# Expert retrieval of a streaming encoder step: tiles 2 to 4 as dense products over all 16384 experts, instead of gathered rows

## The chip, the cores and the metric

The kernel runs on one core of a Trainium2 chip. The metric is the device time of one execution in microseconds; the profile's span, from the first instruction to the last, is a little shorter. Engine names are those of the profile: PE is TensorE, DVE VectorE, ACT ScalarE, POOL GpSimd, SP SyncE.

## What is computed

One layer of an encoder on 16 meta tokens and 512 prompt tokens, and on 64 sample tokens with a cache: RMSNorm, one combined projection, two head groups (attention with forget gates; a gated recurrence evaluated in chunks), an output projection and a residual. Then, for every token, PEER retrieval: 8 heads each score 128 first and 128 second sub-keys, take the best 16 of each, and of the 256 sums the best 16. An expert is a pair (a, b) of sub-keys, so there are 128 x 128 = 16384, each with one row of 1024 in `expert_u` and one in `expert_v`. All is float32.

```python
        top_s, top_j = lax.top_k(cand, PEER_TOPK)
        eidx = jnp.take_along_axis(cidx, top_j, axis=-1)
        gate = jax.nn.softmax(top_s.astype(jnp.float32), axis=-1).astype(xb.dtype)
        act = jax.nn.gelu(jnp.einsum('thkd,td->thk', expert_u[eidx], xb), approximate=False)
        return jnp.einsum('thk,thkd->td', gate * act, expert_v[eidx])
```

Each token so has 128 experts out of 16384. A residual and a last RMSNorm follow.

## The kernel before

The tokens lie in five tiles. Tile 0 holds the 64 sample and the 16 meta tokens (only the samples go through the experts, folded into 64 columns of indices for 128 partitions); tiles 1 to 4 hold 128 prompt tokens each. All engines run hand-written streams with semaphores. First come the projections; those of tiles 1 to 4 are cut into items that fill gaps in tile 0's stage. Then, tile after tile: the attention head by head (scores L1026, exponentials L756, transposes L1037, values L1045), the recurrence (L1073 to L1128), the output projection (transposes L1137, products L1147 with `w_out` in a ring), the second norm (L1472 to L1477), its transpose (L1154), the query projection in two halves of 1024 columns (L1169), its transpose (L1176), the sub-key scores (L1185), and the sort of the best 16 (`sixteen`, L1490 to L1502, up to the indices at L1540 and the gates at L1544), which VectorE does while TensorE goes on to the next tile.

An expert column is one gather: POOL (`gather`, L503 to L505) fetches 128 rows of 4 KB, one per token, by indirect DMA into a ring slot. A key row becomes one dot product on VectorE (`dot`, L1309 to L1311); ScalarE takes the gelu of a tile's dots, VectorE multiplies by the gates (`weights`). A value row is added either on TensorE (`weighted`, L946 to L949: ScalarE makes a diagonal of the weights at L729, and two products of 512 columns add the row into PSUM) or, in the late loop, on VectorE (L1580).

`PLACES` (L81) says how many dots of the tile before and how many values of the tile before that stand at each place of a tile's stage; a plan made from it gives the order on POOL, VectorE, ScalarE and TensorE alike:

```python
PLACES = [("start", 9, 4)] + [(f"head{h}", 6, 2) for h in range(HEADS)] + [
    ("levels", 4, 8), ("masks", 8, 3), ("gram1", 0, 2), ("gram2", 0, 2),
    ("norm", 6, 6), ("out", 11, 0), ("rows", SLOTS, 14), ("top", 0, 34)]
```

"start" is before the first head, "levels" to "norm" are in the recurrence, "out" is before the output projection, "rows" after it, "top" at the sort. Tile 0 has 64 columns, the others 128. The key ring has five slots, the value ring four. Of the values, 64, 96, 96 and 32 of tiles 0 to 3 are added early, at these places; the other 288, and tile 4's 128 dots, are left for the late loop after tile 4's sort, in which POOL gathers into ten slots for TensorE, six for VectorE and four for keys.

## Time and profile before

| | us |
|---|---|
| Runs | 2479.1, 2481.89, 2489.37 |
| Median | 2481.89 |
| Span of the profiled execution | 2471.6 |
| PE busy | 1772.0 (72%) |
| DVE busy | 1439.0 (58%) |
| POOL busy | 1385.1 (56%) |
| ACT busy | 393.7 (16%) |

The profiled execution's device time is not listed by itself; its span lies 10.3 us under the median of the runs. DMA moved 705.84 MB, a mean of 286 GB/s. A busy share is a mean over stages with different limits, so the stages are to be read one by one. An engine's busy time counts neither its waits nor the issue of its DMAs; a busy PE need not be at its full rate.

### The profile page before, as it was taken

Reading aid. Unit: us, or ns where it says so; the run is one execution under the profiler, and the core shown is the slowest. Engines: PE = TensorE matmul, PEld = TensorE weight load, DVE = VectorE, ACT = ScalarE, POOL = GpSimd, SP = SyncE. Lnnn points to the kernel's source line nnn. Section 1 sums busy time; section 2 is a strip of 40 time slices with the busy share of each in tenths; the row PEclk is TensorE's granted clock in tenths of the full one; section 3 lists DMA queues with packets and bytes.
Section 4 is the critical chain, followed back from the end, with each engine's and each line's share of the span. In section 5 each row is a group of like instructions: output and inputs, shape, how many; then the busy total and the mean of one; then the engine's idle time right before and its main releaser. Section 6 shows DMA issues by size and latency. Waiting matters only on the chain.

```text
span 2471.6 us, 16009 instructions
## 1 busy us (share of the span) xinstructions
PE 1772.0 (72%) x4768; PEld 800.5 (32%) x4768; DVE 1439.0 (58%) x2873; ACT 393.7 (16%) x873; POOL 1385.1 (56%) x1197
## 2 busy tenths in 40 slices
PE   5899967346865766876777886777797556566886
PEld 2444433133422422323332433332342112222332
DVE  3335230785777756846765667665582666656544
ACT  2122211111211210211211221211121110000210
POOL 3012100344577667468756557756746577777775
PEclk8789988557986889987889997888999788878899
DMA  9211343457789899789989879889979899999997
GB/s 304 76 52 52 136 152 143 155 207 254 269 278 338 286 341 332 253 291 324 332 336 376 283 262 359 313 326 343 336 246 372 318 357 378 376 361 411 409 382 303
DMA packets 198074, 705.84 MB, mean 286 GB/s; under 512 B 22400, under 2 KB 24656, under 8 KB 195824
## 3 DMA queue, kind: packets, MB, share of 16 engines
q0 software_dynamic: 171552, 629.78, 69.6%
q1 hardware_dynamic: 26448, 75.18, 8.5%
q8 instruction: 34, 0.56, 0.1%
q14 instruction: 40, 0.33, 0.0%
HBM read 688.40 MB, written 16.19 MB: 285 GB/s over the span
## 4 chain that ended last, share of the span: by engine, by line
POOL 26%; PE 23%; DMA 20%; issue 9%; DVE 9%; ACT 3%; DVEq 0%; ACTq 0%; POOLq 0%
POOL arena L505 26%; DMA arena<-peer_expert_v,idx_all 11%; PE PD L949 10%; DMA arena<-peer_expert_u,idx_all 7%; PE PD L884 4%; DVE arena L1311 2%; PE PB L1147 2%; DMA lev<-w_out 2%; PE PC L949 1%; DVE w L1432 1%; PE PC L1045 1%; PE PB L1169 1%; PE PA L1185 1%; ACT L647 1%; DVE w L1430 1%
## 5 line engine op out<-in xcount | busy, mean ns | idle before, releaser
L1311 DVE SCALAR_TENSOR_TENSOR arena<-arena,h 128x1024 f32<-128x1024 f32 x576 | 699.0, 1223 | 381.1 <-DMA arena<-peer_expert_u,idx_all 378.0
L505 POOL DMA_INDIRECT arena<-peer_expert_u,idx_all x576 | 683.4, 1186 | 397.2 <-issue 164.0
L505 POOL DMA_INDIRECT arena<-peer_expert_v,idx_all x576 | 644.5, 1119 | 352.8 <-PE PD L949 213.9
L949 PE MATMUL PD<-arena,diag_v 128*128 128x512 f32 x1152 | 612.7, 680 | 225.8 <-ACT diag_v L729 129.8
L949 PEld LDWEIGHTS PD<-arena,diag_v 128*128 128x128 f32 x1152 | 233.4, 215 | 571.0 <-issue 306.8
L949 PE MATMUL PC<-arena,act 128*128 128x512 f32 x360 | 202.1, 710 | 119.0 <-DMA arena<-peer_expert_v,idx_all 80.2
L949 PE MATMUL PD<-arena,act 128*128 128x512 f32 x360 | 199.2, 698 | 81.2 <-DMA arena<-peer_expert_v,idx_all 79.5
L1580 DVE SCALAR_TENSOR_TENSOR lev<-arena,dots_all,lev 128x1024 f32<-128x1024 f32 x108 | 138.7, 1285 | 131.1 <-DMA arena<-peer_expert_v,idx_all 104.8
L884 PE MATMUL PD<-arena 128*128 128x512 f32 x384 | 174.3, 608 | 0.0
L729 ACT ACTIVATE diag_v<-consts,dots_all 128x128 f32<-128x128 f32 x288 | 107.3, 396 | 319.9 <-PE PD L949 306.6
L949 PEld LDWEIGHTS PC<-arena,act 128*128 128x128 f32 x360 | 75.5, 223 | 245.5 <-issue 190.2
L949 PEld LDWEIGHTS PD<-arena,act 128*128 128x128 f32 x360 | 72.2, 215 | 207.9 <-issue 201.7
L884 PEld LDWEIGHTS PD<-arena 128*128 128x128 f32 x384 | 72.7, 194 | 85.3 <-issue 84.3
L872 ACT ACTIVATE act<-consts,dots_all 128x128 f32<-128x128 f32 x180 | 54.1, 387 | 258.0 <-PE PD L949 132.4
L1147 PE MATMUL PB<-lev,rows_t 128*128 128x512 f32 x160 | 84.8, 685 | 12.6 <-DMA lev<-w_out 6.9
L1169 PE MATMUL PB<-arena,rows_t 128*128 128x512 f32 (+1 forms) x160 | 73.9, 622 | 5.6 <-ACT rows_t L819 5.6
L756 ACT ACTIVATE w<-PA,small 64x576 f32<-64x576 f32 (+5 forms) x48 | 25.3, 528 | 321.5 <-DVE small L1367 318.8
L646 ACT ACTIVATE small<-small 128x1 f32<-128x1 f32 (+1 forms) x17 | 3.5, 204 | 421.1 <-DVE small L1225 421.1
L1169 PE MATMUL PC<-arena,rows_t 128*128 128x512 f32 (+1 forms) x160 | 69.5, 592 | 0.0
L539 POOL TENSOR_TENSOR diag_v<-diag_v,small 128x32 f32<-128x32 f32 x1 | 0.2, 246 | 113.6 <-ACT diag_v L690 113.6
L1045 PE MATMUL PC<-v_pr,w 128*128 128x64 f32 (+2 forms) x240 | 44.2, 312 | 24.5 <-ACT w L774 24.5
L1364 DVE TENSOR_TENSOR PA<-PA,consts 128x128 f32<-128x128 f32 (+4 forms) x56 | 13.9, 249 | 74.0 <-PE PA L1026 73.8
(260 smaller groups left out, 1679.9 us busy)
## 6 DMA issues: line engine op xcount, KB each, us to landing
lev<-w_out SPq DMA_DIRECT2D x40, 512.0 KB, 7.8
arena<-w_in SPq DMA_DIRECT2D x8, 2048.0 KB, 14.5
arena<-peer_expert_u,idx_all POOLq DMA_INDIRECT x576, 6.1
arena<-peer_expert_v,idx_all POOLq DMA_INDIRECT x576, 6.2
arena<-w_in POOLq DMA_DIRECT2D x4, 2048.0 KB, 8.6
arena<-peer_w_query POOLq DMA_DIRECT2D x8, 1024.0 KB, 8.2
act<-staged SPq DMA_DIRECT2D x4, 1796.0 KB, 7.2
staged<-arena POOLq DMA_DIRECT2D x7, 1024.0 KB, 11.5
```

The costliest lines, as they stand in the source:

```text
L505: pool.indirect_dma_start(slot, None, table[0], bass.IndirectOffsetOnAxis(ap=idx_all[:, k:k + 1], axis=0)).then_inc(arrived, 16)
L647: eng.activation(rstd[:, 0:n], rstd[:, 0:n], ACT.Exp, scale=-0.5).then_inc(root_ready, 1)
L729: eng.activation(diag_v[:, (n % RING_V) * P:(n % RING_V + 1) * P], base, ACT.Copy, scale=dots_all[:, k:k + 1]).then_inc(vdiag_done, 1)
L756: eng.activation(w1[0:m, D * (a % 2):D * (a % 2) + n], score_psum(a, n)[0:m, :], ACT.Exp, bias=negmax[0:m, h:h + 1], accum_out=psums[0:m, ...
L872: eng.activation(act[:, place:place + P], ident, ACT.Copy, scale=dots_all[:, bass.ds(at, 1)]).then_inc(diag_done, 1)
L884: last = pe.matmul(out, x[:, c * P:(c + 1) * P], weights[:, c, :], start=(c == 0), stop=(c == DC - 1))
L949: ins = pe.matmul(psum[:, half * 512:(half + 1) * 512], diag, value[:, half * 512:(half + 1) * 512], start=first, stop=last)
L1045: last = pe.matmul(PC[0:m, h * HD:(h + 1) * HD], w2[0:k, at:at + m], value_rows(t, q0, i, k, h // (HEADS // KV_HEADS)), start=(i == 0), st ...
L1147: last = pe.matmul(PB[:, half * 512:(half + 1) * 512], rows_t[:, c * P:(c + 1) * P], w_out_sb[:, slot, half * 512:(half + 1) * 512], start ...
L1169: last = pe.matmul(psum[0:nq, half * 512:half * 512 + 512], rows_t[:, c * P:c * P + nq], w_query_sb[:, c, first:first + 512], start=(c == ...
L1311: eng.scalar_tensor_tensor(out=slot, in0=slot, scalar=1.0, in1=h2[:, :], op0=ALU.mult, op1=ALU.mult, accum_out=out).then_inc(free, 1)
L1580: eng.scalar_tensor_tensor(out=x1, in0=ring_d[:, i, :], scalar=dots_all[:, bass.ds(at, 1)], in1=x1, op0=ALU.mult, op1=ALU.add).then_inc(d_ ...
```

## The change

Tiles 0 and 1 still gather. The 64 dots of tile 0 stay in tile 1's stage, and its 64 values are added at the same places as before; the 128 dots of tile 1 are spread over the stages of tiles 2 to 4 (42, 43 and 43), and its 128 values are gathered during the last stage and added by VectorE. The key ring has four slots, the value ring three.

For tiles 2 to 4 (384 tokens) the sort's results (a, b and the gate of each of 128 slots) are transposed. For each token, VectorE makes two 128 x 128 matrices (slot by a, times the gate; slot by b), and one product on TensorE scatters the gates into a 128 x 128 matrix over all experts. Four tokens make a unit: eight one-hot operations, four products, one eviction on ScalarE into a staging buffer. Every four units ScalarE stores the buffer (1 MB) to DRAM. The units of tile 2 stand in tile 3's stage, those of tile 3 in tile 4's, at places given by `UNITS_MADE` and `UNITS_USED`; those of tile 4 come after its sort. Then a dense loop of 128 chunks, one for each second sub-key b: SP loads 128 rows of the transposed `expert_u` (laid out on the host) and 128 rows of `expert_v`; TensorE makes the dots of 128 experts with 384 tokens (eight products of 384 columns); ScalarE takes the gelu; VectorE multiplies by the gates, loaded for eight chunks at a time; TensorE adds the values into PSUM (three tiles, two products of 512 columns each), two chunks behind. The late loop is gone.

```diff
-RING_U, RING_V, RING_L = 5, 4, 4
-EARLY = [64, 96, 96, 32]
...
+GATHERED = 2
+DENSE = TILES - GATHERED
+DT = DENSE * P
+CHUNKS = NKEY
+GROUPS = S_GROUPS + T_GROUPS
+RING_U, RING_V = 4, 3
 WO_RING = 5
-KEYS_FROM = 2
...
+UNIT, BLOCK = 4, 16
+UNITS = P // UNIT
+BLOCKS = P // BLOCK
+RING_O = RING_V
+G_CHUNKS = 8
+RING_UT, RING_VT, RING_W = 6, 6, 4
+LAG = 2
+V1_FROM, END_0 = 10, 60
...
+UNITS_MADE = [(f"head{h}", 2) for h in range(HEADS)] + [
+    ("levels", 2), ("masks", 3), ("norm", 2), ("out", 1), ("rows", 8)]
+UNITS_USED = [(f"head{h}", 2) for h in range(1, HEADS)] + [
+    ("levels", 2), ("masks", 2), ("gram1", 3), ("rows", 3), ("pq0", 4), ("pq1", 4)]
...
+        def dot_columns(t):
+            if t < 2:
+                return columns_of(0) if t else range(0)
+            cols, n = columns_of(1), TILES - 2
+            return cols[len(cols) * (t - 2) // n:len(cols) * (t - 1) // n]
...
+            for i in range(RING_UT):
+                load_chunk_u(i)
+            for i in range(RING_VT):
+                load_chunk_v(i)
...
+            sp.wait_ge(ps_done, TILES)
+            sp.wait_ge(idxt_done, DENSE)
+            sp.wait_ge(gates_saved, 16 * DENSE * BLOCKS)
+            load_gates(0)
+            load_gates(1)
+            for i in range(CHUNKS):
+                if i + RING_UT < CHUNKS:
+                    sp.wait_ge(dense_done, i + 1)
+                    load_chunk_u(i + RING_UT)
+                if i >= LAG and i - LAG + RING_VT < CHUNKS:
+                    sp.wait_ge(y_added, i - LAG + 1)
+                    load_chunk_v(i - LAG + RING_VT)
+                if i % G_CHUNKS == G_CHUNKS - 1 and i // G_CHUNKS + 2 < CHUNKS // G_CHUNKS:
+                    sp.wait_ge(w_ready, i + 1)
+                    load_gates(i // G_CHUNKS + 2)
+                if i == END_0 + 2:
+                    sp.wait_ge(y_ready, 1)
...
-            beside = list(columns_of(TILES - 1))
-            m = 0
-            for t, group in late:
-                for n in range(late_before[t], late_before[t] + late_groups(t)):
-                    for j in range(GROUP):
-                        k = (group + n - late_before[t]) * GROUP + j
-                        if j in DVE_SLOTS:
-                            i = DVE_SLOTS.index(j)
-                            gather(k, peer_expert_v, ring_d[:, i, :], d_free, ND * n + i + 1, d_in[i])
-                        else:
-                            i = PE_SLOTS.index(j)
...
+            pool.wait_ge(u_free, RING_U + len(columns_of(0)) + SLOTS)
+            for m, k in enumerate(columns_of(1)):
+                gather(k, peer_expert_v, ring_u[:, m % RING_U, :], v1_added, m - RING_U + 1, u_in[m % RING_U])
...
+            def evacuate_units(units):
+                for n in units:
+                    eng.wait_ge(unit_done, n + 1)
+                    per_block = BLOCK // UNIT
+                    if n % per_block == 0 and n:
+                        eng.wait_ge(gates_saved, 16 * (n // per_block))
+                    at = n % per_block * UNIT
+                    eng.activation(stage[:, :, at:at + UNIT].rearrange("p b t -> p t b"),
+                                   PD[:, n % 2 * 512:n % 2 * 512 + 512].rearrange("p (t b) -> p t b", t=UNIT),
+                                   ACT.Copy).then_inc(unit_evac, 1)
+                    if n % per_block == per_block - 1:
+                        eng.wait_ge(unit_evac, n + 1)
+                        eng.dma_start(gates_dram[n // per_block], stage).then_inc(gates_saved, 16)
...
+            turned_indices(TILES - 1)
+            evacuate_units(last_units)
+            for i in range(CHUNKS):
+                eng.wait_ge(dense_done, i + 1)
+                if i >= RING_W:
+                    eng.wait_ge(y_added, i - RING_W + 1)
+                eng.activation(ring_w[:, i % RING_W, :], PD[:, i % 2 * 512:i % 2 * 512 + DT],
+                               ACT.Gelu).then_inc(gelu_dense, 1)
+                if i == END_0:
...
+            def scatter_units(units):
+                for n in units:
+                    pe.wait_ge(onehot_ready, n + 1)
+                    if n % UNITS < 2:
+                        pe.wait_ge(idxt_evac, n // UNITS + 1)
+                    if n >= 2:
+                        pe.wait_ge(unit_evac, n - 1)
+                    first, second = unit_operands(n)
+                    for j in range(UNIT):
+                        at = n % 2 * 512 + j * P
+                        last = pe.matmul(PD[:, at:at + P], first[:, j], second[:, j], start=True, stop=True)
+                    last.then_inc(unit_done, 1)
...
+                    scatter_units(used.get((t, f"pq{n}"), ()))
...
-            with pe.Fori(0, late_total // 2) as pair:
-                for half in range(2):
...
+            turn_indices(TILES - 1)
+            scatter_units(last_units)
+            def dense_dots(i):
+                pe.wait_ge(ut_in[i % RING_UT], 16 * (i // RING_UT + 1))
+                if i >= 2:
+                    pe.wait_ge(gelu_dense, i - 1)
+                for c in range(DC):
+                    last = pe.matmul(PD[:, i % 2 * 512:i % 2 * 512 + DT], ring_ut[:, i % RING_UT, c, :],
+                                     h2t_all[:, c, :], start=(c == 0), stop=(c == DC - 1))
+                last.then_inc(dense_done, 1)
+            def dense_values(i):
+                pe.wait_ge(w_ready, i + 1)
+                pe.wait_ge(vt_in[i % RING_VT], 16 * (i // RING_VT + 1))
+                for z, psum in enumerate((PA, PB, PC)):
+                    last = weighted(psum, ring_w[:, i % RING_W, z * P:(z + 1) * P], ring_vt[:, i % RING_VT, :],
+                                    i == 0, i == CHUNKS - 1)
+                last.then_inc(y_added, 1)
+            pe.wait_ge(unit_evac, DENSE * UNITS)
+            pe.wait_ge(h2t_in, 16 * (DENSE - 1))
+            pe.wait_ge(h2t_kept, 1)
+            pe.wait_ge(ps_read, TILES)
             pe.wait_ge(qt_evac, 2 * TILES)
-            with pe.Fori(0, late_total // 2) as pair:
-                for half in range(2):
...
+            for i in range(CHUNKS + LAG):
+                if i < CHUNKS:
+                    dense_dots(i)
+                if i >= LAG:
+                    dense_values(i - LAG)
...
+            def one_hots(units):
+                iota = consts[:, C_IOTA:C_IOTA + NKEY]
+                for n in units:
+                    z = n // UNITS
+                    eng.wait_ge(idxt_evac, z + 1)
+                    if n < RING_O:
+                        eng.wait_ge(v_free, RING_V + len(value_order))
+                    else:
+                        eng.wait_ge(unit_done, n - RING_O + 1)
+                    first, second = unit_operands(n)
+                    for j in range(UNIT):
+                        row = z * 3 * P + n % UNITS * UNIT + j
+                        a, b, gate = (turned_idx[:, row + c * P:row + c * P + 1] for c in range(3))
+                        eng.tensor_scalar(first[:, j], iota, a, gate, ALU.is_equal, ALU.mult)
+                        last = eng.tensor_scalar(second[:, j], iota, b, None, ALU.is_equal)
+                    last.then_inc(onehot_ready, 1)
...
+            def chunk_weights(i):
+                eng.wait_ge(gelu_dense, i + 1)
+                g, b = i // G_CHUNKS, i % G_CHUNKS
+                if b == 0:
+                    eng.wait_ge(g_in[g % 2], 16 * (g // 2 + 1))
+                w = ring_w[:, i % RING_W, :].rearrange("p (k t) -> p k t", t=BLOCK)
+                eng.tensor_tensor(w, w, ring_g[g % 2][:, :, b, :], ALU.mult).then_inc(w_ready, 1)
...
+            one_hots(last_units)
+            taken = 0
+            for i in range(CHUNKS):
+                chunk_weights(i)
+                goal = SLOTS * (i - V1_FROM + 1) // (CHUNKS - V1_FROM) if i >= V1_FROM else 0
+                for m in range(taken, goal):
+                    add_value(m)
+                taken = goal
...
+            eng.wait_ge(y_added, CHUNKS)
+            for t in range(1, TILES):
+                x1 = x1_end[t]
+                if t >= GATHERED:
+                    link(eng.tensor_tensor(x1, x1, (PA, PB, PC)[t - GATHERED][:, :], ALU.add))
+                link(eng.tensor_tensor_reduce(rows_t[:, :], x1, x1, 1.0, 0.0, ALU.mult, ALU.add, ss[:, t - 1:t]))
+            inverse_root(TILES - 1, D)
+            for t in range(1, TILES):
+                eng.scalar_tensor_tensor(out=x1_end[t], in0=x1_end[t], scalar=rstd[:, t - 1:t], in1=rows[:, :],
                                          op0=ALU.mult, op1=ALU.mult).then_inc(y_ready, 1)
```

## Rows read from the trace of the kernel before

**Rows 1.** Windows by stage: us, busy us (instructions) of PE, PEld, DVE, ACT, POOL, PEclk, DMA share, GB/s.
```profile
439.00:642.00 203.00, 103.89 (x369) 62.08 (x370) 147.22 (x336) 29.75 (x57) 90.45 (x68) 0.66 0.62 219
642.00:999.00 357.00, 236.98 (x652) 112.76 (x651) 252.30 (x561) 56.47 (x123) 233.23 (x192) 0.81 0.87 307
999.00:1399.00 400.00, 301.92 (x822) 139.23 (x822) 253.39 (x561) 69.81 (x155) 266.50 (x224) 0.88 0.88 318
1399.00:1797.00 398.00, 303.13 (x852) 141.76 (x850) 256.26 (x572) 71.76 (x156) 262.07 (x224) 0.88 0.88 319
1863.00:2472.00 609.00, 400.87 (x720) 147.70 (x720) 336.61 (x430) 70.27 (x203) 441.82 (x412) 0.85 0.96 369
```

**Rows 2.** Groups by line: busy us, mean ns of one | idle before, releasers.
```profile
L505 POOL DMA_INDIRECT arena<-peer_expert_u,idx_all x576 | 683.4, 1186 | 397.2 <-issue 164.0 <-DVE arena L1311 137.7 <-DVE idx_all L1540 95.4
L1311 DVE SCALAR_TENSOR_TENSOR arena<-arena,h 128x1024 f32<-128x1024 f32 x576 | 699.0, 1223 | 381.1 <-DMA arena<-peer_expert_u,idx_all 378.0
L949 PE MATMUL PD<-arena,diag_v 128*128 128x512 f32 x1152 | 612.7, 680 | 225.8 <-ACT diag_v L729 129.8 <-DMA arena<-peer_expert_v,idx_all 94.9
```

**Rows 3.** Timeline of PE: start, us; query projection of tile 3, then values.
```profile
1357.82 14.00 PE L1169 MATMUL PB<-arena,rows_t 128*128 128x512 f32 x32 [1.11 <-ACT rows_t L819]
1371.66 13.90 PE L1169 MATMUL PC<-arena,rows_t 128*128 128x512 f32 x32
...
1797.31 8.82 PE L949 MATMUL PD<-arena,diag_v 128*128 128x512 f32 x20 [0.91 <-ACT diag_v L729]
...
2297.02 20.02 PE L949 MATMUL PC<-arena,act 128*128 128x512 f32 x40 [10.92 <-ACT act L872]
```

**Rows 4.** Windows of two of those stretches, columns as in rows 1.
```profile
2297.00:2317.00 20.00, 19.98 (x41) 8.77 (x42) 7.41 (x6) 5.52 (x19) 15.55 (x15) 0.87 1.03 411
...
1357.80:1385.60 27.80, 27.78 (x66) 12.42 (x67) 20.84 (x34) 1.02 (x1) 21.54 (x18) 1.00 0.90 302
```

**Rows 5.** Chain of waits in tile 1's stage: start, us, what.
```profile
504.82 0.30 issue
...
519.31 1.81 PE PA L1073 x8
...
571.32 1.98 PE PA L1137 x8
...
591.76 1.23 DVE w L1472
...
641.24 1.80 PE PB L1185 x16
```

**Rows 6.** Timeline of DVE and PE, tiles 1 and 2: start, us, what.
```profile
471.87 1.30 PE L1026 MATMUL PA<-k_pr,qa 128*128 128x144 f32 x4 [14.33 <-ACT qa L742]
...
643.21 1.67 DVE L1490 MAX8 lev<-PA 128x8 f32<-128x128 f32 x8
...
696.14 0.23 DVE L1540 CAST idx_all<-lev 128x128 int32<-128x128 f32 x1
...
698.11 0.60 PE L981 MATMUL PB<-consts,act 128*64 128x128 f32 x4
...
712.65 0.62 PE L1026 MATMUL PA<-k_pr,qa 128*128 128x272 f32 x2
...
899.42 1.13 PE L1147 MATMUL PB<-lev,rows_t 128*128 128x512 f32 x2 [0.53 <-DMA lev<-w_out]
...
943.84 1.04 PE L1154 MATMUL PA<-consts,rows 128*128 128x128 f32 x8
```

**Rows 7.** DMA issues by line: count, KB of one, median us from issue to landing.
```profile
arena<-peer_expert_u,idx_all POOLq DMA_INDIRECT x576, 6.1
...
staged<-arena POOLq DMA_DIRECT2D x7, 1024.0 KB, 11.5
...
y_dram<-rows_t SPq DMA_DIRECT2D x4, 512.0 KB, 2.8
```

**Rows 8.** Lines 1523 and 705: duration of one in ns, least, median, most.
```profile
L1523 DVE TENSOR_SCALAR lev<-lev x5: 188/219/220, 458.2 to 1834.0; 128x128 uint32<-128x128 uint32 x4, 128x64 uint32<-128x64 uint32 x1
...
L705 ACT ACTIVATE arena<-PD x20: 597/597/598, 146.6 to 356.2; 128x512 f32<-128x512 f32 x20
```

More of the change, by code:

```diff
@@ L326, in early_columns @@
         def early_columns(t):
[L327 to L328 removed]
+            return columns_of(t) if t == 0 else range(0)
         def columns_of(t):
@@ L348, in build @@
                     n_values = min(FIRST_TOP, len(early))
-                if place == "rows" or place == "top" and t == TILES - 1:
+                if place == "rows":
                     n_values = len(early) - values_taken
@@ L356, in build, with unit_operands @@
         value_rank = {k: i for i, k in enumerate(value_order)}
-        def late_groups(t):
-            return T_GROUPS - len(early_columns(t)) // GROUP
-        late = [(t, S_GROUPS + T_GROUPS * t - late_groups(t)) for t in range(1, TILES)]
-        late_total = sum(late_groups(t) for t in range(1, TILES))
-        late_before = {t: sum(late_groups(i) for i in range(1, t)) for t in range(1, TILES)}
+        made, used = {}, {}
+        for t in range(GATHERED + 1, TILES):
+            first = (t - 1 - GATHERED) * UNITS
+            for places, at in ((made, UNITS_MADE), (used, UNITS_USED)):
+                n = first
+                for place, count in at:
+                    places[t, place] = range(n, n + count)
+                    n += count
+                assert n == first + UNITS
+        last_units = range((DENSE - 1) * UNITS, DENSE * UNITS)
+        def unit_operands(n):
+            both = ring_v[:, n % RING_O, :].rearrange("p (o t k) -> p o t k", o=2, t=UNIT)
+            return both[:, 0], both[:, 1]
         def score_psum(a, n):
@@ L599, in _ @@
                     of_keys, of_values, tile = plan[t, place]
-                    if of_keys and of_keys[0] == columns_of(t - 1)[0]:
-                        pool.wait_ge(chosen, t)
+                    for tile in range(GATHERED):
+                        if of_keys and of_keys[0] == columns_of(tile)[0]:
+                            pool.wait_ge(chosen, tile + 1)
                     for i in range(max(len(of_keys), len(of_values))):
@@ L786, in _ @@
                             diagonals(t, f"head{h}")
+                            evacuate_units(used.get((t, f"head{h}"), ()))
                         item_evacs(t, ("head", "meta")[n_q] + str(h))
@@ L1060, in _ @@
                             early_values(t, f"head{h}")
+                            scatter_units(used.get((t, f"head{h}"), ()))
                         project_items(t, ("head", "meta")[n_q] + str(h))
@@ L1151, in _ @@
                 early_values(t, "rows")
+                scatter_units(used.get((t, "rows"), ()))
                 pe.wait_ge(h2_ready, t + 1)
@@ L1316, in some_dots @@
                 for k in plan[t, place][0]:
-                    if k == columns_of(t - 1)[0]:
-                        eng.wait_ge(h2_copied, t)
-                        if t == 1:
+                    for tile in range(GATHERED):
+                        if k == columns_of(tile)[0]:
+                            eng.wait_ge(h2_copied, tile + 1)
                             eng.wait_ge(h2_doubled, 16)
@@ L1371, in _ @@
                             some_dots(t, f"head{h}")
+                            one_hots(made.get((t, f"head{h}"), ()))
                         item_sigmoids(t, ("head", "meta")[n_q] + str(h))
@@ L1445, in _ @@
                 some_dots(t, "norm")
+                one_hots(made.get((t, "norm"), ()))
                 item_sigmoids(t, "norm")
@@ L1462, in _ @@
                 some_dots(t, "out")
+                one_hots(made.get((t, "out"), ()))
                 item_sigmoids(t, "out")
@@ L1479, in _ @@
                 some_dots(t, "rows")
+                one_hots(made.get((t, "rows"), ()))
                 eng.wait_ge(ps_done, t + 1)
@@ new lines, in add_value @@
+            def add_value(m):
+                if m == 0:
+                    eng.wait_ge(x1_in, 16 * (TILES - 1))
+                    eng.wait_ge(wgt_done, 2)
+                else:
+                    eng.wait_ge(v1_added, m)
+                k = columns_of(1)[m]
+                n = len(columns_of(0)) + SLOTS + m
+                eng.wait_ge(u_in[m % RING_U], 16 * (n // RING_U + 1))
+                eng.scalar_tensor_tensor(out=x1_end[1], in0=ring_u[:, m % RING_U, :], scalar=dots_all[:, k:k + 1],
+                                         in1=x1_end[1], op0=ALU.mult, op1=ALU.add).then_inc(v1_added, 1)
@@ new lines, in _ @@
+            one_hots(last_units)
[6 more added lines that the diff above has]
+                taken = goal
+                if i == END_0:
+                    x1 = x1_end[0]
+                    eng.wait_ge(first_end_in, 32)
+                    link(eng.tensor_tensor(x1, x1, rows_t[:, :], ALU.add))
+                    eng.wait_ge(final_gain_in, 16)
+                    mean_square(x1, rows_t[:, :])
+                    eng.scalar_tensor_tensor(out=x1, in0=x1, scalar=rstd[:, 0:1], in1=rows[:, :],
+                                             op0=ALU.mult, op1=ALU.mult).then_inc(y_ready, 1)
```

305 lines of the change are left out of this document (141 added, 164 removed).

## The prediction

> **What bounds the kernel now.** I read the windows by stage first [rows 1]. Tile 0 ends at 439 us. Tile 1's stage, which has 64 gathers, takes 203 us at a DMA share of 0.62; tiles 2 to 4 take 357, 400 and 398 us at 0.87 to 0.88, and the late loop, which adds the values that were left, takes 609 us at 0.96 and 369 GB/s, with TensorE busy for 401 of them; the sort of tile 4 lies between, from 1797 to 1863. So from tile 2 on the gathers set the pace. The groups by line [rows 2] say how many: 576 gathers of each table, and a dot of 1.22 us for each key gather (1.31 with its accumulator read). TensorE has time to spare there, and that is what the change means to use. What its time costs is the next thing to read. The 288 early values of 1024 columns each appear as 1152 matmuls of 512 columns: an fp32 product is two records. The query projection shows two halves of 16 products each, 32 records, 27.74 us from the first to the end of the last [rows 3], at a granted clock of 1.00, the 2.4 GHz level [rows 4]. So one fp32 product of 512 columns costs **0.866 us**, with its weight load hidden.
>
> **The change, part by part.** The sum runs along the span of the profiled execution, 2471.6 us; the median of the runs, 2481.89, is 10.3 us above it, and I add that at the end.
>
> **Tile 0** stays: 439 us.
>
> **Tile 1** keeps its 64 dots, but the key ring has 4 slots instead of 5. A slot's cycle is 0.30 of issue [rows 5], 6.1 to landing [rows 7] and 1.31 for the dot: 7.7 us, 1.54 per gather with five slots (about what the queue itself needs: 0.30 + 1.19 [rows 2]), 1.93 with four. Some 42 of the dots stand in stretches with nothing else to do: 42 x 0.33 = 14. Stage: **217 us** instead of 203.
>
> **Tile 2** (before: 357) loses 86 of 128 dots. It opens with the sort of tile 1, 53 us, beside which TensorE adds 27 values of tile 0; both ended together [rows 6] (643.21 to 696.14 and to 698.11), at 2.03 per value. With three value slots instead of four a value takes (0.3 + 6.1 + 1.7) / 3 = 2.7, so 73 us and TensorE is late. Then 16 to the first score (14.5 before [rows 6], and a little for the slower ring). Heads: tile 1 took 47.4 us with three gathers a head [rows 5, 6] (scores from 471.87, recurrence from 519.31), 5.9 each; two gathers need at least 3.0; I take 4.4, 35 in all. The recurrence stays near tile 1's 52 us [rows 5] (519.31 to 571.32), with 13 values: 55. Output projection 20 [rows 5] (571.32 to 591.76). Then TensorE waits for 14 values that the queue interleaves with dots, 43 us before [rows 6] (899.42 + 1.13 to 943.84), 45 now, and 37 for the query path. **281 us.**
>
> **Tiles 3 and 4** (400 and 398) lose 85 dots and all their values each, and get 32 units: eight one-hot operations of 128 columns on VectorE, four 128-column products, one eviction, and a 1 MB store for every four units. One such VectorE operation alone is 0.219 us [rows 8]; in a row its end overlaps the next, so I take 0.16, 1.3 per unit (0.22 is the upper bound, 1.75 per unit). The VectorE page of the Trainium skill (VectorE: DVE Perf Modes, section on the TRN2 errata) states 58 cycles and half a cycle per fp32 element for such an operation, an estimate of 0.127 us and 1.0 per unit; the row beside it is longer, and by the page the sum would be some 13 us lower. Eight products take 1.80 us [rows 5], so a unit's four take 0.9, and its eviction 0.6 [rows 8]. Heads: two dots 2.6, two units 2.6, and the 2.0 that tile 1 has beside its dots: 7.2 x 8 = 58 in tile 3, 64 in tile 4 with its wider scores. Sort and start 59, recurrence 54, projection 20. The last part gets a new chain: norm 7, sixteen dots 28 (four ready, twelve at 1.93), and only then VectorE makes the units that TensorE wants between the halves of the query projection: 5 + 1, the second half 14, the last four units 4, keys 9: 68. **259 and 266 us.** The stores and their waits are on ScalarE, with the exponentials queued behind; one stage buffer takes the next unit only when the last store has landed. A 512 KB store landed after 2.8 us and a 1 MB one, in a busier stretch, after 11.5 [rows 7]; I take about 5, nearly hidden by two heads.
>
> **After tile 4**: sort 55. The last 32 units have no cover: per four, store 5, eviction 2.6, issue 0.4, **70 us** with the first four (115 with stores of 11.5; 42 if VectorE alone set it).
>
> **The dense stage**: 128 chunks, each with eight products of 384 columns and six of 512, that is 12 products of 512: 1536 x 0.866 = 1330. The load of weights under a 384-column product has 0.32 us per record and is taken as hidden. Each chunk reads 1 MB of experts, 0.2 MB of gates and, for most, one 0.5 MB gather, 1.7 MB in 10.4 us, 167 GB/s where the late loop moves 369. ScalarE's gelu and VectorE's mask and value addition are under 3 us a chunk, and the two chunks of lag cover them. The prefetch begins under tile 4; the first gates come after the last store, some 10 us partly beside the first three chunks' dots. **1340 us.** It replaces the late loop's 609.
>
> **The end**: three additions, four sums of squares and four scalings at about the dot's 1.22 [rows 2], one root on two engines (some 6), and a 512 KB store of 2.8 [rows 7] with its wait: 24 us.
>
> Sum: 439 + 217 + 281 + 259 + 266 + 55 + 70 + 1340 + 24 = 2951, and 10.3 for the median: **2960 us**, 19% slower. The change cuts 768 gathers, 403 MB, and writes and reads 184 MB for the dense way. That is less DMA, but about 380 us saved before the late loop stands against 730 more in it.
>
> **The rivals.** A. *TensorE is twice as cheap as I count*, the one on the other side: if a record were a whole product, the dense stage would be 1536 x 0.434 = 667, and the time 2298, faster. It decides at 862 us for the stage, 6.7 per chunk. Against it: 32 records for the 16 products of each query half, and four for each value. TensorE: Matmul & The Clock Gate of the Trainium skill (Part 1) goes further that way: N cycles of 2.4 GHz and 2.5 ns from one matmul to the next, measured on bf16, an estimate of 332 us for the stage; these rows are fp32 and show four times that. Chance 0.03, 0.01 of it for a stage that ends near 862.
> B. *The store chain on ScalarE*: with 11.5 us per store the last units take 45 more, and in each of tiles 3 and 4 about seven waits of up to 6 us delay the exponentials: 3005 to 3090. For it: a single stage buffer, in-order ScalarE. Against: DMA is far emptier than when that row was measured. 0.20.
> C. *The clock is not full in the dense stage*: twenty busy microseconds of the late loop were granted 0.87 [rows 4] and ten values took 20.0 us [rows 3], 1.0 per product, so 1537 and 3167 in all. Against: that stretch begins after a wait, and the clock was at 1.00 wherever TensorE had just been busy. 0.05.
> D. *The front shrinks further*: tiles 2 to 4 at tile 1's 203 and 25 for their full sort, 228 each, 122 less: 2838. 0.08.
>
> **How the numbers follow.** My forecast has 0.64. It alone spans 2880 to 3060: 80 less if heads and sorts go toward D, 25 more if a record costs 0.441 as five values in a row suggest [rows 3] (8.82 for 20 records), the rest from unit and store bounds. The range 2880 to 3080 leaves out A, C, most of D and the top of B, some 0.17. About 0.5% (12 us) is what a measurement of this kernel can tell from no change. Faster by that: 0.02, from A. Within it: 0.01, from A. Slower: 0.97, the forecast with B, C and D.
>
> **What would show it.** Right: 128 chunks of 10.4 us with TensorE busy for over 95% and the clock at 1.00; DMA near 170 GB/s there; 192 gathers of each table; stages of 217, 281, 259, 266. Wrong: a dense chunk below 6.7 us, TensorE waiting there for weights or gates, or stages of tiles 2 to 4 still near 400 us.

## The result, and the profile after

Three runs of the changed kernel took 2973.02, 2977.01 and 2977.52 us. Against 2481.89 us the median is 1.200 times as long (95% interval 1.195 to 1.205): 20% slower, 17 us above the forecast of 2960 us and inside its range. The profiled span is 2975.6 us, 1.9 us below the device time of the same execution (2977.52). The forecast had added 10.3 us to its span of 2951 us, so by the span it missed by 24.6 us.

The windows of the changed kernel by stage: tiles 1 to 4, the last 32 units, the dense stage (columns as in [rows 1]; tile 0 ends at 439.5 us, tile 4's sort lies from 1499.2 to 1554 us, and the end takes the last 20 us).

```profile
439.50:654.40 214.90, 102.40 (x376) 62.73 (x376) 148.26 (x336) 29.75 (x57) 84.89 (x67) 0.68 0.59 204
654.40:956.20 301.80, 231.04 (x657) 106.17 (x656) 148.58 (x389) 54.38 (x120) 115.37 (x107) 0.90 0.64 218
956.20:1228.00 271.80, 140.93 (x683) 98.50 (x683) 205.97 (x645) 61.92 (x87) 55.35 (x43) 0.77 0.43 149
1228.00:1499.20 271.20, 154.45 (x723) 108.82 (x723) 208.53 (x652) 67.81 (x91) 54.63 (x43) 0.73 0.46 159
1554.00:1633.40 79.40, 47.89 (x257) 45.38 (x257) 58.52 (x256) 32.45 (x33) 0.00 (x0) 0.74 0.30 120
1633.40:2955.60 1322.20, 1322.20 (x3584) 681.96 (x3584) 229.89 (x265) 69.67 (x135) 125.56 (x124) 1.00 0.54 166
```

The stages of tiles 2 to 4 fell from 1155 us [rows 1] to 845, as the gathers that set their pace left. But the late loop's 609 us became 79 of units, 1322 of dense products and 20 of closing work. In the last window TensorE is busy in all of the 1322.20 us, at a granted clock of 1.00, and DMA moves 166 GB/s where it moved 369 before: the bound has gone from the DMA queue to TensorE.

| Stage, us of span | forecast | measured |
|---|---|---|
| Tile 0 | 439 | 439.5 |
| Tile 1 | 217 | 214.9 |
| Tile 2 | 281 | 301.8 |
| Tiles 3, 4 | 259, 266 | 271.8, 271.2 |
| Sort of tile 4 | 55 | 54.8 |
| Last 32 units | 70 | 79.4 |
| Dense stage | 1340 | 1322.2 |
| End | 24 | 20.0 |
| Sum | 2951 | 2975.6 |

The groups by line that answer to [rows 2] and [rows 8]: busy us, mean ns of one, idle before and its releasers.

```profile
L1316 PE MATMUL PD<-k_pr,arena 128*128 128x384 f32 x2048 | 683.5, 487 | 1.1 <-ACT arena L808 1.1
...
L1032 PE MATMUL PA<-arena 128*128 128x512 f32 x512 | 240.6, 592 | 0.0
...
L581 POOL DMA_INDIRECT arena<-peer_expert_u,idx_all x192 | 237.3, 1236 | 619.8 <-DVE arena L1440 491.5 <-DVE idx_all L1698 93.3 <-issue 35.0
...
L1474 DVE TENSOR_SCALAR arena<-consts,turned_idx 128x128 f32<-128x128 f32 x384 | 133.0, 347 | 36.3 <-PE PD L1073 34.7 <-ACT turned_idx L798 1.5
...
L808 ACT ACTIVATE arena<-PD 128x512 f32<-128x512 f32 x96 | 95.3, 1053 | 110.1 <-PE PD L1073 64.3 <-DMA gates_dram<-arena 45.6
```

L1316 are the dots, two records for each of 1024 products; in front of them TensorE was idle for 1.1 us in all. L1032 are the values (PB and PC have the same row). 192 gathers of each table are left of 576. L808, the eviction of a unit, is the surprise: 1.053 us for the shape that took 0.597 at L705 [rows 8], and before it 45.6 us of waiting for the store of the gates.

A chunk in the steady state, timeline of PE (start, duration):

```profile
1656.41 5.32 PE L1316 MATMUL PD<-k_pr,arena 128*128 128x384 f32 x16
1661.57 1.88 PE L1032 MATMUL PA<-arena 128*128 128x512 f32 x4
1663.28 1.88 PE L1032 MATMUL PB<-arena 128*128 128x512 f32 x4
1665.00 1.88 PE L1032 MATMUL PC<-arena 128*128 128x512 f32 x4
1666.72 5.32 PE L1316 MATMUL PD<-k_pr,arena 128*128 128x384 f32 x16
```

The starts are 10.31 us apart. The dots take 5.16 of it (0.645 for each product of 384 columns), the values three times 1.72 (0.858 for each of 512). The query projection gave 0.866 [rows 3].

DMA issues of the changed kernel, median us from issue to landing, beside [rows 7]:

```profile
arena<-peer_expert_ut SPq DMA_DIRECT2D x128, 512.0 KB, 3.3
arena<-peer_expert_v SPq DMA_DIRECT2D x128, 512.0 KB, 4.4
gates_dram<-arena ACTq DMA_DIRECT2D x24, 1024.0 KB, 3.9
```

### The profile page after: what moved, and what is told of

The parts are those of the page before. It is cut to its first block, busy times and chain, and to the rows that moved or that the text cites. A ratio compares the mean times of both kernels' runs of the same rounds, so it can differ in the third digit from the quotient of the medians.

```text
span 2975.6 us, 20651 instructions
## 1 busy us (share of the span) xinstructions
PE 2368.3 (80%) x7513; PEld 1278.5 (43%) x7513; DVE 1207.8 (41%) x2979; ACT 398.8 (13%) x673; POOL 493.0 (17%) x429
## 4 chain that ended last, share of the span: by engine, by line
PE 61%; DVE 17%; DMA 8%; ACT 3%; issue 2%; POOL 1%; DVEq 0%; ACTq 0%; POOLq 0%
PE PD L1316 22%; PE PC L1032 7%; PE PB L1032 7%; PE PA L1032 7%; DMA arena<-peer_expert_u,idx_all 4%; PE PD L967 3%; PE PD L1032 3%; DMA arena<-peer_expert_v,idx_all 2%; PE PB L1260 2%; DVE arena L1440 2%; PE PC L1283 2%; DVE arena L1474 2%; PE PD L1073 2%; POOL arena L581 1%; DMA gates_dram<-arena 1%
## 5 line engine op out<-in xcount | busy, mean ns | idle before, releaser
L1316 PE MATMUL PD<-k_pr,arena 128*128 128x384 f32 x2048 | 683.5, 487 | 1.1 <-ACT arena L808 1.1
L1316 PEld LDWEIGHTS PD<-k_pr,arena 128*128 128x128 f32 x2048 | 390.1, 191 | 300.4 <-issue 61.9
L581 POOL DMA_INDIRECT arena<-peer_expert_v,idx_all x192 | 198.5, 1034 | 1482.0 <-DVE w L1727 1301.9
L581 POOL DMA_INDIRECT arena<-peer_expert_u,idx_all x192 | 237.3, 1236 | 619.8 <-DVE arena L1440 491.5
L1440 DVE SCALAR_TENSOR_TENSOR arena<-arena,h 128x1024 f32<-128x1024 f32 x192 | 231.0, 1222 | 94.4 <-DMA arena<-peer_expert_u,idx_all 93.7
L1032 PE MATMUL PB<-arena 128*128 128x512 f32 x512 | 240.6, 592 | 0.0
L1032 PE MATMUL PA<-arena 128*128 128x512 f32 x512 | 240.6, 592 | 0.0
L1032 PE MATMUL PC<-arena 128*128 128x512 f32 x512 | 240.6, 592 | 0.0
L1032 PE MATMUL PD<-arena,diag_v 128*128 128x512 f32 x256 | 143.7, 700 | 61.4 <-DMA arena<-peer_expert_v,idx_all 32.9
L1032 PEld LDWEIGHTS PC<-arena 128*128 128x128 f32 x512 | 97.3, 190 | 122.5 <-issue 122.5
L1032 PEld LDWEIGHTS PB<-arena 128*128 128x128 f32 x512 | 97.3, 190 | 122.5 <-issue 122.5
L1032 PEld LDWEIGHTS PA<-arena 128*128 128x128 f32 x512 | 97.3, 190 | 95.6 <-issue 62.2
L1032 PEld LDWEIGHTS PD<-arena,diag_v 128*128 128x128 f32 x256 | 51.2, 217 | 140.8 <-issue 77.2
L808 ACT ACTIVATE arena<-PD 128x512 f32<-128x512 f32 x96 | 95.3, 1053 | 110.1 <-PE PD L1073 64.3
```

The costliest lines, as they stand in the source:

```text
L581: pool.indirect_dma_start(slot, None, table[0], bass.IndirectOffsetOnAxis(ap=idx_all[:, k:k + 1], axis=0)).then_inc(arrived, 16)
L808: eng.activation(stage[:, :, at:at + UNIT].rearrange("p b t -> p t b"), PD[:, n % 2 * 512:n % 2 * 512 + 512].rearrange("p (t b) -> p t b", ...
L1032: ins = pe.matmul(psum[:, half * 512:(half + 1) * 512], diag, value[:, half * 512:(half + 1) * 512], start=first, stop=last)
L1316: last = pe.matmul(PD[:, i % 2 * 512:i % 2 * 512 + DT], ring_ut[:, i % RING_UT, c, :], h2t_all[:, c, :], start=(c == 0), stop=(c == DC - 1))
L1440: eng.scalar_tensor_tensor(out=slot, in0=slot, scalar=1.0, in1=h2[:, :], op0=ALU.mult, op1=ALU.mult, accum_out=out).then_inc(free, 1)
```

## The experiments

**Is it TensorE's columns, or what feeds it?** Half of the contraction of the dots is left out, loads and all else stay; in a second kernel the loads stay out instead: the experts of all chunks are those of the first six, and tile 1's values are neither gathered nor added.

```diff
-                for c in range(DC):
+                for c in range(DC // 2):
```

> Leaves out half of the contraction of the dense dots (four of eight products per chunk); all loads, gelus, masks and value products stay. If TensorE's columns set the pace of the dense stage, it loses 128 x 4 products of 384 columns at 0.65 us, 331 us: about 2646 us. If loads, weight loads or the waits between the engines set it, the time stays within 30 us of 2977.

```diff
-                if i + RING_UT < CHUNKS:
-                    sp.wait_ge(dense_done, i + 1)
-                    load_chunk_u(i + RING_UT)
...
-            for m, k in enumerate(columns_of(1)):
-                gather(k, peer_expert_v, ring_u[:, m % RING_U, :], v1_added, m - RING_U + 1, u_in[m % RING_U])
...
-                for m in range(taken, goal):
-                    add_value(m)
```

> Leaves out the expert loads after the first six chunks of each table (the rings are read again as they are) and tile 1's 128 value gathers with their additions; every product, gelu and mask stays. If TensorE's columns set the pace of the dense stage, nothing changes there: 2977 us, within 10. If DMA or VectorE takes part in it, the stage (166 GB/s before, some 20 then) shortens by more than 30 us.

Half the dots: 2654.81 us, ratio 1.073 (1.066 to 1.080). Without loads: 2980.84 us, ratio 1.205 (1.197 to 1.213). The windows of the two dense stages, the first kernel's and the second's (columns as above):

```profile
1638.60:2633.00 994.40, 991.90 (x2560) 487.14 (x2560) 229.63 (x265) 69.55 (x135) 125.24 (x124) 1.00 0.72 221
```

```profile
1641.00:2962.00 1321.00, 1319.94 (x3584) 680.88 (x3584) 76.71 (x138) 69.73 (x135) 0.00 (x0) 1.00 0.08 20
```

512 products of 384 columns less took off 1322 - 994 = 328 us, 0.64 each, their price in the timeline. The same DMA bytes in 994 us raise the rate to 221 GB/s and hold nothing up. With the DMA share at 0.08 instead of 0.54 and VectorE's work down to a third, the stage stays as long: all of that is hidden.

**What would turn the sign: the price of a record.** Rival A said that the change wins if the dense stage ends near 862 us. Cheaper products are to be had with bfloat16 operands: POOL loads and converts the chunks, ScalarE makes a bfloat16 copy of the turned tokens, VectorE writes masked weights in bfloat16.

```diff
-                sp.dma_start(ring_ut[:, i % RING_UT], peer_expert_ut[i]).then_inc(ut_in[i % RING_UT], 16)
+                pool.dma_start(ring_ut[:, i % RING_UT], peer_expert_ut[i]).then_inc(ut_in[i % RING_UT], 16)
...
+            eng.activation(h2t_b[:, :, :], h2t_all[:, :, :], ACT.Copy).then_inc(h2t_half, 1)
...
-                eng.tensor_tensor(w, w, ring_g[g % 2][:, :, b, :], ALU.mult).then_inc(w_ready, 1)
+                eng.tensor_tensor(wb, w, ring_g[g % 2][:, :, b, :], ALU.mult).then_inc(w_ready, 1)
```

> The dense products alone get bf16 operands: POOL's queue loads the expert chunks and converts them, ScalarE makes a bf16 copy of the 384 turned tokens, VectorE's mask writes bf16 weights; sums stay fp32. If the four-fold cost of fp32 columns is what the dense way pays, the products fall to about a quarter (1322 to 330 us; the Trainium skill, TensorE: Matmul & The Clock Gate, Part 1, gives 0.216 us for 512 bf16 columns, an estimate of 332) and the stage is then set by DMA, 1.74 MB a chunk at the late loop's 369 GB/s, 4.7 us, 604 in all: about 2260 us, between 2200 and 2400, faster than before. If something else in the loop stands just behind TensorE (the gelu and mask chain, POOL's issue of loads), it stays above 2600.

2225.12 us, ratio 0.899 (0.895 to 0.904): faster than both kernels. A chunk that waits for nothing, timeline of PE:

```profile
1652.39 0.59 PE L1045 MATMUL PA<-arena 128*128 128x512 bf16 x2
1652.82 0.59 PE L1045 MATMUL PB<-arena 128*128 128x512 bf16 x2
1653.26 0.59 PE L1045 MATMUL PC<-arena 128*128 128x512 bf16 x2
1653.69 1.46 PE L1329 MATMUL PD<-arena 128*128 128x384 bf16 x8
1654.99 0.59 PE L1045 MATMUL PA<-arena 128*128 128x512 bf16 x2
```

One record per product, and 2.60 us for the chunk instead of 10.31: a product of 512 columns takes 0.216 us (two in 0.43) against 0.858. TensorE: Matmul & The Clock Gate of the Trainium skill (Part 1) gives 512 / 2.4 GHz + 2.5 ns, an estimate of 0.216; for bfloat16 the trace agrees, and the fp32 rows stand at four times that. So what rival A supposed, that a record is a whole product, holds for bfloat16 operands, at half the price of a record that it reckoned with (0.434). But the stage does not fall to 128 x 2.6 = 333 us; it takes 570. What sets it then is settled by the last experiment.

**Tile 2's heads.** The eight values that stand in tile 2's heads are left out, gathers and products.

```diff
+                if t == 2 and place[0:4] == "head":
+                    of_values = []
```

> Leaves out the eight values of tile 0 that stand in tile 2's heads, one per head, with their gathers. The heads of tile 2 took 59 us where 35 were forecast. If the value itself is the miss (TensorE at its lower clock, in series with the head's chain, about 3.6 us each), the heads fall to some 32 us and the time by 24 to 30, to about 2950. If the dot's gather sets the pace of a head, or the head's own chain does, the time falls by less than 10.

2953.86 us, ratio 1.194 (1.186 to 1.202), a span 23.8 us shorter. This interval overlaps that of the changed kernel, so the traces of the stage decide. The chain of waits through a head of the changed kernel (start, us, what), then of this one:

```profile
750.00 1.03 PE PA L1135 x2
751.05 0.31 DVE PA L1511
751.38 0.45 DVE small L1513
...
753.04 0.30 ACT diag_v L792
753.48 3.75 PE PD L1032 x4
757.23 1.05 PE PC L1154 x6
```

```profile
748.63 1.73 PE PC L1156 x6
750.36 1.03 PE PA L1137 x2
...
751.75 0.45 DVE small L1515
...
753.45 1.73 PE PC L1156 x6
```

In the changed kernel a value stands between a head's softmax and the product with the keys' values. It takes up to 3.75 us at four records: the one at 753.48 us ran at a granted clock of 0.50, the 1.2 GHz level. At 1.00, the 2.4 GHz level, another head's took 1.96. Over all the heads (738.3 to 797.6 us) the granted clock is 0.74. 59.3 us shrink to 37 (735.4 to 772.4): 2.8 for each of the eight values. The edit takes out their gathers too, but in front of these values TensorE waited for ScalarE's diagonals (16.4 us in all) and for no gather. The whole stage of tile 2 is 18 us shorter; what follows the heads takes over 4 us more. Even without values a head takes 4.6 us. That is TensorE, VectorE and ScalarE in turn, with the products at the slow end too (1.73 for six records, 1.02 in others).

**The value ring.** A fourth slot, its place being half of the staging buffer.

```diff
-RING_U, RING_V = 4, 3
+RING_U, RING_V = 4, 4
...
-        stage = arena[:, (2 * DC + RING_U + RING_V) * D:(2 * DC + RING_U + RING_V + 2) * D].rearrange(
+        stage = arena[:, (2 * DC + RING_U + RING_V - 1) * D:(2 * DC + RING_U + RING_V + 1) * D].rearrange(
```

> The ring of value rows gets a fourth slot, as before the change; the place of it is half of the staging buffer, free until tile 3. If the shorter ring costs 27 x (2.7 - 2.0) = 18 us in tile 1's sort, as the prediction has it, tile 1 takes about 197 us instead of 215, tile 2 a few us less, and the kernel 2952 to 2962 us. If the values follow TensorE's own work and the gathers' landing, whatever the ring, nothing changes: 2972 to 2980 us.

2955.8 us, ratio 1.197 (1.192 to 1.201). The expectation put the 18 us into the wrong stage: the sort of tile 1 runs at the start of tile 2's stage, as the prediction has it. Tile 1 did not move (214.4 us); tile 2 fell by 17.2 us, to 284.6, in a kernel whose ratio again overlaps the changed kernel's. The window of its tile 2:

```profile
653.86:938.48 284.62, 223.79 (x656) 105.23 (x656) 148.04 (x389) 53.91 (x120) 117.35 (x106) 0.90 0.66 229
```

TensorE's values there, from 654 to 724 us, in the changed kernel and then in this one:

```profile
L1032 PE MATMUL PD<-arena,diag_v 128*128 128x512 f32 x108 | 53.7, 631 | 15.4 <-DMA arena<-peer_expert_v,idx_all 14.4 <-ACT diag_v L792 0.8
```

```profile
L1032 PE MATMUL PD<-arena,diag_v 128*128 128x512 f32 x116 | 55.8, 630 | 7.6 <-ACT diag_v L792 3.9 <-DMA arena<-peer_expert_v,idx_all 3.5
```

The wait for gathers falls from 14.4 to 3.5 us (the second stretch holds two values more, those before the first head); the 27 values take 53 us, 1.96 each, instead of 68, 2.5 each. These 15 us are what the slot is worth by the trace; the other two lie within what tile 2 differs by between executions (last section).

**The staging buffer and the eviction.** Two edits on the last units. The last eight blocks alternate between two buffers (the second lies in the key ring, which is free by then); and, by itself, the eviction writes one run of 512 values instead of every sixteenth.

```diff
-                    eng.activation(stage[:, :, at:at + UNIT].rearrange("p b t -> p t b"),
+                    eng.activation(stages[odd][:, :, at:at + UNIT].rearrange("p b t -> p t b"),
...
-                        eng.dma_start(gates_dram[n // per_block], stage).then_inc(gates_saved, 16)
+                        eng.dma_start(gates_dram[block_], stages[odd]).then_inc(gates_saved[odd], 16)
```

> The last eight blocks of four units alternate between two staging buffers, so that an eviction no longer waits for the store of the block before. In the changed kernel ScalarE waits 6.15 us in a block for that store to land (from 1592.36 us, where the store is issued, to 1598.48 us), and a block takes 9.5 to 12.2 us where 32 one-hots at 0.23 us take 7.3 us. Theory 1, the staging buffer sets the last units: the stage from 1554 to 1633 us (79.4 us) shrinks to VectorE's 8 x 7.3 = 58 us and what drains behind it, 62 to 68 us, and the kernel takes 2960 to 2967 us. Theory 2, the one-hots set it, as the prediction had it with 1.75 us for a unit: 77 to 80 us as before, and the kernel stays at 2972 to 2980 us.

```diff
-                    eng.activation(stage[:, :, at:at + UNIT].rearrange("p b t -> p t b"),
+                    flat = stage.rearrange("p b t -> p (b t)")[:, at * P:(at + UNIT) * P]
+                    eng.activation(flat.rearrange("p (t b) -> p t b", t=UNIT),
```

> The eviction of a unit writes its four columns of the staging buffer as one run of 512 values instead of every sixteenth value; the gates then lie in another order in memory, so that the gates of the dense products are read from wrong places. Theory 1, the scattered writing is what makes an eviction 1.05 us where the eviction of [rows 8] takes 0.60 us: it falls to about 0.60 us, and as the four evictions of a block follow the store's landing, two of them back to back, some 1 to 1.8 us of each of the last eight blocks go, 8 to 14 us, and up to as much again in the stages of tiles 3 and 4: 2950 to 2970 us. Theory 2, the eviction's length is that of reading 512 values in this layout or it is covered by the one-hots: 2973 to 2980 us.

Two buffers: 2958.94 us, ratio 1.197 (1.193 to 1.202). Contiguous eviction: 2959.46 us, ratio 1.199 (1.194 to 1.203). These ratios overlap the changed kernel's, so the stages decide. Timeline of ACT, a block of the changed kernel (the longest of seven: in the others the wait for the store is 3.95 to 3.98 us), of the kernel with two buffers, of the one with the contiguous eviction, and, by line, the evictions of the last:

```profile
1592.36 0.33 ACTq L813 DMA_DIRECT2D gates_dram<-arena  x1
1598.48 1.88 ACT L808 ACTIVATE arena<-PD 128x512 f32<-128x512 f32 x2 [6.15 <-DMA gates_dram<-arena]
1601.73 1.04 ACT L808 ACTIVATE arena<-PD 128x512 f32<-128x512 f32 x1 [1.37 <-PE PD L1073]
1603.43 1.04 ACT L808 ACTIVATE arena<-PD 128x512 f32<-128x512 f32 x1 [0.67 <-PE PD L1073]
1604.51 0.33 ACTq L813 DMA_DIRECT2D gates_dram<-arena  x1
```

```profile
1577.60 0.33 ACTq L825 DMA_DIRECT2D gates_dram<-arena  x1
1578.34 1.05 ACT L820 ACTIVATE arena<-PD 128x512 f32<-128x512 f32 x1 [0.77 <-PE PD L1085]
...
1584.83 0.33 ACTq L825 DMA_DIRECT2D gates_dram<-arena  x1
```

```profile
1574.12 0.33 ACTq L814 DMA_DIRECT2D gates_dram<-arena  x1
1578.04 1.08 ACT L809 ACTIVATE arena<-PD 128x512 f32<-128x512 f32 x2 [3.95 <-DMA gates_dram<-arena]
...
1583.09 0.33 ACTq L814 DMA_DIRECT2D gates_dram<-arena  x1
```

```profile
L809 ACT ACTIVATE arena<-PD 128x512 f32<-128x512 f32 x96 | 54.2, 589 | 113.3 <-PE PD L1074 77.3 <-DMA gates_dram<-arena 36.1
```

From one store to the next: 12.15 us here, and 9.9 in the mean over the last seven blocks (1564.11 to 1633.37); 7.24 with two buffers, in all but the first block; 8.7 with the short eviction. The wait for the store's landing is gone with two buffers. What is left, 7.24 us for 32 one-hot operations, 0.226 each, is VectorE's pace (it waits for nothing in these blocks): 1.81 per unit, a little above the upper bound of 1.75 that the prediction gave. From the first of the eight stores to the first dot it is 69.3, 50.4 and 60.6 us. The short eviction took 589 ns for the same 512 values. SBUF — State Buffer of the Trainium skill (in Door 1: The DMA port swizzle) says that four fp32 values share a line of SBUF and that each access which crosses to a new line pays; an eviction that writes every sixteenth value does that with each. The trace agrees, 1053 against 589 ns; that the line is the reason is not shown, since no other distance was run.

**Do the gains add?** The changed kernel again on one chip with the version that has both the fourth value slot and two buffers, and with that version in bfloat16:

> The changed kernel as it is, beside the next two on the same chip: 2970 to 2980 us, or a ratio of 1.20 to the kernel before. It is the base for the differences of a few us in the single edits.

> The fourth value slot and the two staging buffers together; the value ring of the dense stage is one slot shorter (5), for want of a semaphore. If the value ring costs 17 us in tile 2's sort and the single staging buffer 19 us in the last units, as their traces show, and neither covers the other, the kernel takes 36 us less than the changed kernel on this chip: a span of 2936 to 2942 us. If the two share a path (the clock, the DMA queues), the sum is smaller: 2950 to 2960 us. The shorter ring of the dense stage costs nothing by the run without loads.

> As before with bfloat16 operands in the dense products as well: the version with bfloat16 and two staging buffers took 2210.85 us, the fourth value slot takes off 15 to 17 us in tile 2: 2194 to 2200 us. If the dense stage, which waits for the DMA engines, feels the value ring of five slots, 2205 to 2230 us.

| | us | ratio, 95% interval |
|---|---|---|
| Changed kernel again | 2979.84 | 1.202 (1.200 to 1.205) |
| Four slots, two buffers | 2941.29 | 1.187 (1.184 to 1.189) |
| The same with bfloat16 | 2196.9 | 0.886 (0.884 to 0.888) |

The first two intervals lie apart: 38.5 us, against 17 + 19 from the single edits. They add. In bfloat16, two buffers alone came before that:

> The dense products with bfloat16 operands (as in the run of that name, 2225 us) and the two staging buffers for the last eight blocks. The bfloat16 version waits for the DMA engines in its dense stage, the staging buffers shorten the stage ahead of it: if the gains add, 2225 - (11 to 17) = 2208 to 2214 us. If the expert chunks that are loaded behind the last projection are what the dense stage is waiting for anyway, nothing is gained: 2220 to 2228 us.

2210.85 us, ratio 0.895 (0.891 to 0.899): 14 us less than 2225.12, and the value slot took off another 14. The first step's intervals overlap; in the traces the stretch from the first of the last eight stores to the first dot fell from 69.8 to 50.7 us, as in fp32.

**What sets the bfloat16 dense stage.** VectorE waits there for tile 1's value gathers and POOL for a free slot among four; the slots, POOL's own work or the DMA engines could be the cause. Eight slots, issued further ahead:

```diff
+        ring_1 = spare[:, 0:RING_U + RING_V, :]
...
-                ahead = min(max(0, SLOTS * (i + 3 - V1_FROM + 1) // (CHUNKS - V1_FROM)), SLOTS)
+                ahead = min(max(0, SLOTS * (i + 7 - V1_FROM + 1) // (CHUNKS - V1_FROM)), SLOTS)
```

> The fastest version so far (bfloat16 products, two staging buffers, four value slots: 2196.9 us) with eight slots instead of four for tile 1's value gathers in the dense stage; the four more are the value ring, free by then, and the gathers are issued seven chunks ahead instead of three. In the bfloat16 runs VectorE waits for these gathers in the whole dense stage, and POOL's next gather waits for VectorE to free a slot. If the four slots set that stage, by the gathers' time to land, it falls from 570 us toward 450, and the kernel to 2080 to 2150 us. If the DMA engines do (9 tenths busy and 283 GB/s in every slice of it), nothing changes: 2185 to 2205 us.

2197.95 us, ratio 0.888 (0.884 to 0.892): no change. Windows of the same 400 us, with four slots and then with eight:

```profile
1700.00:2100.00 400.00, 244.40 (x1197) 115.86 (x1218) 167.36 (x191) 46.79 (x92) 202.72 (x271) 0.97 1.09 283
```

```profile
1700.00:2100.00 400.00, 243.18 (x1203) 115.66 (x1223) 165.74 (x190) 46.89 (x92) 203.27 (x270) 0.98 1.09 283
```

With eight slots VectorE no longer waits for gathers (231 us of the 400 before) but for the gelu, which waits for TensorE, and TensorE for the expert loads. Those land after 21.3 us instead of 15.4; share and rate stayed. POOL waits in 197 and 198 of the 400 us, so its own work does not set the pace. It is the DMA engines. The profile lists a converted chunk as 256 KB, its bfloat16 size, though 512 KB of fp32 are read, so 283 GB/s is what arrives. With the 176 chunk loads of this window at their fp32 size, some 398 GB/s are read, an estimate from these rows: no less than the late loop's 369 [rows 1].

## Why the prediction was right, point by point

The mechanism was right; that the total came so close is in part luck. The sum of 2951 is 48.7 us too low in some stages and 24.1 too high in others, 24.6 too low in all. The 10.3 us added for the median hid part of that: here the device time is 1.9 us above the span. The closing remark, about 380 us saved before the late loop against 730 more in it, does not follow from the sum's own terms: these save 346 us up to the end of tile 4's sort and add 825 for last units, dense stage and end in place of the loop. Measured were 309 and 813.

**TensorE's columns set the new end: shown.** 12 products of 512 per chunk, two records each, is what the timeline has. At 0.861 us for one (1322.2 / 1536) the stage came 18 us under 1340: 8 us from the price, and the 10 for late gates did not appear, since TensorE waits 1.1 us once. Loads, gelu, masks and tile 1's additions are hidden, as forecast.

**Tile 1, the end and the sort** came within 4 us. In tile 1 VectorE's waits for key gathers grew from 16.6 to 31.2 us, the 14 us of the forecast; but its two cycles, 1.93 and 1.54, would have given 0.39 for a gather, not 0.33, and 16 in all. That the missing fifth slot is the reason was not tested by itself.

**Tile 2's heads were the mis-sized term**: "I take 4.4, 35 in all", and 59.3 were measured, 24 over, where tile 2 as a whole is 21 over. That step took tile 1's heads and let them shrink with the gathers. But the engines' own turns take 4.6 us with no value at all, and the value in series, which tile 1's heads do not have and for which the step had no term, adds 2.8, in a stretch whose clock is 0.74. Tile 2's first part was 5 us shorter than forecast: its 27 values took 2.5 each, not 2.7. The mechanism, three slots, is shown by the fourth.

**Tiles 3 and 4**, 13 and 5 us over. Tile 3's heads took 61.0 us (forecast 58) and tile 4's 64.0 (64). The recurrence, "near 54", took 61.4 and 60.7, and tile 3's last part 73.0 instead of 68 (the parts named for tile 4 add up to 265, not 266). One-hots at 0.226 instead of 0.16, with evictions at 1.05 instead of 0.6, lie in all of these places. With the short eviction tiles 3 and 4 take 532 us, counted from the start of tile 2's sort (956 us in the changed kernel) to that of tile 4's (1499 us); in the changed kernel it is 543 and 544 in its two traces, and 538 to 543 in those of the six other fp32 kernels, which have the same work there. So the eviction's length accounts for 6 to 11 of the 18 us. The rest was not taken apart. VectorE: DVE Perf Modes of the Trainium skill (TRN2 errata) led to an estimate of 0.127 for a one-hot. The trace, 0.226, does not agree; the row beside it [rows 8] at 0.219 does. The same section adds that its 58 cycles under-predict a single operation and that about 150 were measured; with these the estimate is 0.223, and the trace agrees.

**Last units**: 79.4 for 70. The chain was named rightly (store, evictions, issue), and the store landed after 3.9, not 5. The eviction failed: "2.6" for four (0.6 each make 2.4) was 4.2, and the row it came from, L705, writes contiguous values. The contiguous eviction gives 8.7 us back, close to the miss of 9.4. That the two agree so well is luck: ScalarE also waits for the third and the fourth unit of a block, 1.37 and 0.67 us in the one shown, for which the sum had no term, and the shorter store made up for it.

**The rivals.** A: refuted for fp32 by the half dots (0.64 for a product of 384 columns), and borne out in bfloat16, where the stage ends below 862 and the kernel is faster. B: a single buffer does cost, 19 us in the last units, but at 3.9 us per store and not at 11.5; in tiles 3 and 4 together ScalarE waited eight times for a store, 15.7 us in all, and what that delayed was not tested. C: the clock stayed at 1.00 through the dense stage. D: tiles 2 to 4 ended 43 to 74 us above its 228.

## What to carry to other kernels

Before gathers are traded for dense products, multiply the columns by the price of one record of that operand type, and set the sum against the stage that it replaces: here 1536 products at 0.86 us stood against a loop of 609 us, and bfloat16 alone changed the sign. Work that is put between the steps of a serial chain costs at the clock that this chain is granted, not at the busy one. A price for an eviction is taken from a row with the same distances between its elements.

## What was not expected of the hardware

- An eviction of 128 x 512 values from PSUM takes 1053 ns when it writes every sixteenth element and 589 to 597 ns when it writes them in a row.
- The same early value, four records, took 1.96 us in one head, at a granted clock of 1.00, and 3.75 in three others, at 0.50. The stage of tile 2 differs between executions of one kernel: 301.8 us here and 311 in the run beside the combined version, where the heads took 63 us; what decides was not tested.
- Converting loads issued by POOL, fp32 to bfloat16, fill the DMA engines (share 1.09) at a counted 283 GB/s, where the late loop before reached 369 [rows 1]. The count takes the converted size; by the size that is read it is some 398.
